# Start addresses of the large on-chip buffers moved to multiples of 512 bytes in a two-block fp32 kernel

**Trace summary.** How to read it: one execution, slowest core, us unless ns; L and a number is a source line. 1 busy time by engine, 2 the same in 40 slices (tenths; PEclk the granted TensorE clock), 3 DMA queues, 4 the chain that set the end, 5 groups by cost and what they waited for, 6 DMA issues and landing times.

```text
span 3201.4 us, 33344 instructions
## 1 busy us (share of the span) xinstructions
PE 2975.1 (93%) x14369; PEld 2438.5 (76%) x14369; DVE 1397.3 (44%) x1924; ACT 992.4 (31%) x1234; POOL 91.4 (3%) x96
## 2 busy tenths in 40 slices
PE   6999998589999987999997899999999998899997
PEld 5878777478877766888785688888888886688886
DVE  4345246733532565323364533234333364544234
ACT  3322332233233222213344432224222253342122
POOL 0010000100100001000100000000000010000000
PEclk9999999799999988999999999999999999999999
DMA  5122111222121202322531123222232351123222
GB/s 188 66 90 75 66 66 54 69 92 77 55 92 43 90 27 100 106 92 92 118 94 42 66 93 107 102 95 94 104 106 92 109 104 53 66 79 114 97 92 79
DMA packets 40659, 275.84 MB, mean 86 GB/s; under 512 B 5492, under 2 KB 5682, under 8 KB 8768
## 3 DMA queue, kind: packets, MB, share of 16 engines
q1 hardware_dynamic: 35136, 253.77, 23.3%
q0 software_dynamic: 4560, 16.27, 2.3%
q10 hardware_dynamic: 816, 3.67, 0.3%
HBM read 269.50 MB, written 2.10 MB: 85 GB/s over the span
## 4 chain that ended last, share of the span: by engine, by line
PE 85%; DVE 9%; ACT 4%; issue 1%; DMA 0%; ACTq 0%; DVEq 0%; POOLq 0%
PE G L350 14%; PE G L352 14%; PE G L351 14%; PE G L362 11%; PE G L364 11%; PE G L363 11%; DVE w_lo L1281 2%; PE A L595 1%; ACT w_hi L906 1%; PE A L496 1%; PE A L834 1%; PE A L812 1%; ACT work L1230 1%; PE A L822 1%; PE A L610 1%
## 5 line engine op out<-in xcount | busy, mean ns | idle before, releaser
L1281 DVE TENSOR_TENSOR w_lo<-raw,w_hi 128x2048 fp32r<-128x2048 f32 x236 | 536.8, 2275 | 865.5 <-ACT w_hi L906 864.7
L350 PE MATMUL G<-xT_hi,w_hi 128*128 128x512 f32 (+1 forms) x2272 | 865.8, 381 | 27.3 <-DVE xT_lo L1322 8.8
L351 PE MATMUL G<-xT_lo,w_hi 128*128 128x512 f32 (+1 forms) x2272 | 855.9, 377 | 0.0
L352 PE MATMUL G<-xT_hi,w_lo 128*128 128x512 f32 (+1 forms) x2272 | 855.8, 377 | 0.0
L906 ACT ACTIVATE w_hi<-raw 128x2048 fp32r<-128x2048 f32 x236 | 447.4, 1897 | 988.3 <-PE G L364 538.2
L350 PEld LDWEIGHTS G<-xT_hi,w_hi 128*128 128x128 f32 x2272 | 432.1, 190 | 119.8 <-issue 19.7
L352 PEld LDWEIGHTS G<-xT_hi,w_lo 128*128 128x128 f32 x2272 | 432.2, 190 | 77.6
L351 PEld LDWEIGHTS G<-xT_lo,w_hi 128*128 128x128 f32 x2272 | 432.3, 190 | 74.5
L362 PE MATMUL G<-w_hi,h_hi 128*128 128x512 f32 x704 | 279.5, 397 | 0.0
L364 PE MATMUL G<-w_hi,h_lo 128*128 128x512 f32 x704 | 278.9, 396 | 0.0
L363 PE MATMUL G<-w_lo,h_hi 128*128 128x512 f32 x704 | 278.8, 396 | 0.0
(11 more groups left out here) (270 smaller groups left out, 3002.5 us busy)
## 6 DMA issues: line engine op xcount, KB each, us to landing
raw<-in_stream SPq DMA_DIRECT2D x240, 1024.0 KB, 4.9
lnr<-in_ln_rows POOLq DMA_DIRECT2D x6, 1024.0 KB, 5.4
row<-in_rows POOLq DMA_DIRECT2D x6, 512.0 KB, 8.1
fA<-in_mem POOLq DMA_DIRECT2D x2, 1024.0 KB, 7.6
x<-in_x ACTq DMA_DIRECT2D x1, 2048.0 KB, 10.7
out<-x SPq DMA_DIRECT2D x4, 512.0 KB, 2.6
shift_t<-work POOLq DMA_DIRECT2D x32, 62.0 KB, 13.8
cst<-in_const ACTq DMA_DIRECT2D x1, 1474.0 KB, 13.8
```

Source lines behind the costliest of these rows:

```text
L350: mm(o, a, hi[:, c, at:at + n], start=start and own_start, stop=False, **k)
L351: mm(o, a, lo[:, c, at:at + n], start=False, stop=False, **k)
L352: return mm(o, wl[:, col:col + P], hi[:, c, at:at + n], start=False, stop=stop, **k)
L1281: tt(w_lo[:, s, 0:nk, :], raw[:, r, 0:nk, :], w_hi[:, s, 0:nk, :].bitcast(F32), ALU.subtract).then_inc(lo_done, 1)
```

**Timings so far.**

| | value |
|---|---|
| profiled execution | 3203.17 us, span 3201.4 us |
| PE busy | 2975.1 us (93%) |
| DVE, ACT, POOL busy | 1397.3 us (44%), 992.4 us (31%), 91.4 us (3%) |
| weight stream queue (q1) | 23.3% of 16 engines' span |
| chain that ended last | PE 85%, DVE 9%, ACT 4%, issue 1%, DMA 0% |
| mean granted TensorE clock | 0.976 of full speed |
| matmuls of 512 columns with `xT` or `w` moving (L350 to L352, L362 to L364) | 3 x (1952 + 384) |
| matmuls of 512 columns with `h`, `mixT` or `y` moving (L362 to L364) | 3 x (704 + 256 + 192) |
| one block's transfer `raw<-in_stream`, issue to landing | 4.9 us |

**Task.**

```python
def hybrid_layer(x, mem, ...):
    proj = rmsnorm(x, pre_g) @ w_in                  # 512x1024 @ 1024x6664
    ...                                              # four mixers, 4 x 512 wide
    y = jnp.concatenate([y_ret, y_ssd, y_sb, y_mem], axis=-1) @ w_out
    return x + rmsnorm(y, post_g)

def second_block(x, ...):
    for l in range(DEPTH):
        x = layer_norm(ALPHA * x + 0.5 * swiglu(x, ...), ...)    # 1024 -> 2816 -> 1024
        proj = x @ w_in[l]
        ...                                          # pooling, convolution, attention
        x = layer_norm(ALPHA * x + y, ...)
        x = layer_norm(ALPHA * x + 0.5 * swiglu(x, ...), ...)
```

**Modification.** No instruction is added or removed; only start addresses change. A pad of 92 words (368 bytes) stands ahead of `ident`, and every large buffer behind it then starts at a multiple of 512 bytes of its partition, so before the change `ident` started 144 bytes past such a multiple. By the sizes of the buffers `x`, `xT`, `raw`, `w_hi` and `w_lo` also started 144 bytes past one before; `fA` to `mixT_lo` of region `one` 352 bytes; `lnr`, `cst2`, `work` of region `two` 336 bytes; `qkv`, `bm`, `y2` and `h` of region `two` 240 bytes. The small buffers (statistics, taps, rows, `small`) move behind the large ones of their region, and the statistics to an address above both regions.

```diff
+BELOW_RS = 28164
...
+        sb("to_512_bytes", [P, 92])
         ident = sb("ident", [P, N0])
         x = sb("x", [P, TILES, D])
         xT_hi = sb("xT_hi", [P, DCH, SEQ], F32R)
...
         w_lo = sb("w_lo", [P, 2, KB, BC], F32R)
-        rs_v = sb("rs_v", [P, 16])
-        rs_r = sb("rs_r", [P, 16])
-        rs_t = sb("rs_t", [P, 16])
-        stats = sb("stats", [P, 16, 6])
-        mean_var = sb("mean_var", [P, 16, 2])
+        with ExitStack() as over:
+            sb("below_rs", [P, BELOW_RS], on=over)
+            rs_v = sb("rs_v", [P, 16], on=over)
+            rs_r = sb("rs_r", [P, 16], on=over)
+            rs_t = sb("rs_t", [P, 16], on=over)
+            stats = sb("stats", [P, 16, 6], on=over)
+            mean_var = sb("mean_var", [P, 16, 2], on=over)
         one = ExitStack()
-        cst = sb("cst", [P, N1], on=one)
-        row = sb("row", [P, ROW1], on=one)
-        conv = sb("conv", [P, 8, 5], on=one)
-        wdt = sb("wdt", [P, 8, 8], on=one)
-        wdt_hi = sb("wdt_hi", [P, 8, 8], F32R, on=one)
-        wdt_lo = sb("wdt_lo", [P, 8, 8], F32R, on=one)
         fA = sb("fA", [P, 4, 512], on=one)
...
-        small = sb("small", [P, 12, 32], on=one)
...
         mixT_lo = sb("mixT_lo", [P, 4, SEQ], F32R, on=one)
+        cst = sb("cst", [P, N1], on=one)
+        row = sb("row", [P, ROW1], on=one)
+        conv = sb("conv", [P, 8, 5], on=one)
+        wdt = sb("wdt", [P, 8, 8], on=one)
+        wdt_hi = sb("wdt_hi", [P, 8, 8], F32R, on=one)
+        wdt_lo = sb("wdt_lo", [P, 8, 8], F32R, on=one)
+        small = sb("small", [P, 12, 32], on=one)
         one.close()
...
         lnc = sb("lnc", [P, 3 * DEPTH, 2, 8], on=two)
+        sb("to_512", [P, 24], on=two)
```

**Forecast.** TensorE was taken to bound the kernel; 77 us from 7008 matmuls and 62 us from 3456, perhaps 5 to 10 us from narrower ones, less waits and clock, left about 132 us: 3070 us, range 3045 to 3180 us.

**Outcome.** Change in run time: -0.43%.

The changed kernel took 3188.54 us, the median of 5 runs (3185.87 to 3191.06), against 3202.52 us before (5 runs, 3201.52 to 3203.57). The ratio is 0.9957, 95% interval 0.9943 to 0.9972: faster by 14.0 us, or 0.43%. The forecast was 3070 us with a range of 3045 to 3180 us.

The account below looks back on a forecast made before the run.

Parts of the forecast that it names:

- The bound on TensorE: Whole kernel: TensorE busy for 93% of the span, on the last-ending chain for 85%, mostly streaming 512-column matmuls.
- The step that failed: 512-column matmuls: aligned operands give 215 to 217 ns a step; 7008 save 77 us, 3456 save 62 us.
- Two stretches with two offsets: TensorE's stream: 226.7 ns a matmul with xT and w at 144 bytes, 234.0 ns with h at 240.
- the faster stretch: Matmuls of xT and w, both taken at 144 bytes past 512: twelve in 2.72 us, 226.7 ns each.
- The rival in the prediction: 512-column matmuls: only operands at 240 or 352 bytes gain, 25 us, 3177 us; no chance of its own given.
- to a denser stream: TensorE's stream: a lower granted clock, with waits at starts of units, gives a little of the gain back.
- The statistics' new place: Moved statistics buffers: their place or a lower clock costs some microseconds if matmul distance follows stage kind; 3210 us.
- the slow side: Whole kernel: matmul distance follows the kind of stage, not the address; 3210 us; chance of slower 0.02.
- The 5 to 10 us hoped for: Narrower matmuls on TensorE: they may add 5 to 10 us to the saving.

Follow-up runs that it names:

- one program: The changed kernel with its first 512-column matmul of one unit near 1265 us issued 104 times more: 3208.88 us, ratio 1.0014.

**Why the prediction was wrong in size, and where the gain comes from.**

**The main cause of the measured gain.** Before the change, h, y2 and mixT, stationary in 3456 of the 10464 matmuls of 512 columns, started at 224 and 352 bytes past a multiple of 512, and the w that moves over all but 96 of them at 128 (compiled addresses; the account ahead has 240, 352 and 144, and calls h, mixT and y the moving ones). Such a pair cost 233 to 234 ns from start to start; pairs that start at the same place cost 226.7 ns. The change put all at 0, which made every pair equal. The 3401 of these matmuls that ran at full clock in both traces gained 22.8 us, and all others at full clock 0.0. What counts is that they are equal: with all large buffers at 224 the kernel took 3189.61 us and kept 226.7 ns. With nothing but two pads that bring mixT, y2 and h to the 128 of w, it took 3191.24 us (ratio 0.9956, that of the full change 0.9957). With w alone moved to 224, both kinds of matmul went to 233.3 ns and the kernel to 3238.93 us (one run).

**The bound on TensorE was right.** Its matmuls carry 84% of the chain after, 85% before, and no other engine or queue took over. DMA (4.9 to 4.8 us a block), VectorE (1397.3 to 1396.3 us busy) and ScalarE gained next to nothing.

**The step that failed.** The prediction took most of the excess over 512 columns at 2.4 GHz (213.3 ns), some 11 of 13.4 ns and 18 of 20.7 ns, as a cost of rows that start off a memory boundary, and expected 215 to 217 ns on one. For the 7008 matmuls between xT and w that was 77 us, and it came to nothing: they took 226.7 ns with both at 128 before, with both at 0 after and with both at 224. For the 3456 others the sum had 62 us, 18 ns each; some 7 ns each came, 22.8 us. The 13.4 ns is a cost of these matmuls that none of the three common starts changed; what it is made of wasn't tried. Two stretches with two offsets can't tell an absolute address from a difference. In the faster stretch both operands lay at the same offset, and that was to be seen before. So was that six matmuls with h at its slow place took 226.7 ns each near 2206 us, where a small buffer at that same place moved over it.

The Trainium skill, in "TensorE: Matmul & The Clock Gate", section "Back-to-back issue gap", gives N / 2.4 + 2.5 ns for an isolated gap at full clock, 216 ns for 512 columns. This kernel's stream, with a weight load for each matmul, isn't that case: it took 226.7 ns where both starts agree, and the measurement decides.

**The rival in the prediction** said that the excess of the faster stretch is the usual cost of such matmuls, and that only those with an operand at 240 or 352 bytes gain, 3456 times 7.3 ns, 25 us, 3177 us. It had the right matmuls and nearly the right size, 22.8 us. But it tied the gain to the place of an operand that it took to be the moving one, and not to the difference between two starts. The 3188.54 us lie above its 3177 us mostly by the clock.

**What took 8 us of it back was the clock.** The prediction named a lower granted clock as something that comes back "to a denser stream", among small losses. It took 8.4 us, over a third of the 22.8, and the denser stream alone doesn't bring it on. The first neighbourhood attention was reached 504.3 us after the clock's last return to full, in the kernel before 509.3 us after it, and ran 23.9 us at 1.2 GHz where the kernel before had 3.4 us: 400 matmuls of it took 98.2 us, not 90.9. Right ahead of it, from 1720 to 1740 us, TensorE's matmuls were busy for 14.91 of 20 us before and 14.92 after. With 5.9 us of added matmuls near 1265 us the distance was 510.2 us, the stretch vanished, and the kernel took 3184.46 us, where 3194.4 us was expected if the stretch had stayed. At a mean clock near 0.976, that of the kernel before, the alignment is worth some 25 us (19.0 measured against its own reference and 5.9 added). What makes this stage fall to half clock stays open: at the same attention a layer later, a long stretch stands at 915.9 us from the last return and none at 916.1 us.

**The other misses were small.** The statistics' new place, feared on the slow side, cost nothing: the kernel with the two pads alone, which leaves them where they were, took the same time within the intervals. The 5 to 10 us hoped for in the 256-column matmuls didn't come, as they stay at 120 ns from start to start.

**What to carry to other kernels.**

Where matmuls of 512 columns stream back to back, compute the start of both operands within 512 bytes and make them the same; which value it is made no difference among 0, 128 and 224. A few words of padding were worth 7 ns in 234, 3% of each such matmul. Before reading an effect as one of absolute place, look for a stretch in the same trace where both operands share a place that isn't aligned. A gain of half a per cent has to be read against the granted clock of each stretch: a kernel that comes to a sparse stage a few microseconds earlier can lose a third of its gain there, or win it back, with no instruction to blame.

**What the runs showed of the hardware.**

- The cost is in the difference of two addresses. Steps of 512 columns: 226.7 ns at equal offsets, 233 to 234 ns where all pairs of a stream differ by 96 or by 224 bytes, and 230 to 236 ns in the kernel that mixes differences from 32 to 192. The Trainium skill, in "TensorE: Matmul & The Clock Gate", section "Step-by-step: what each phase is for", calls the two SBUF read connections of TensorE, for the moving operand and for the weight load, independent. Here the pace of a stream depended on how the two starts lay to each other (226.7 ns against 230 to 236), which two connections without influence on each other don't explain. Whether they interfere or something else does stays open.
- For 256 columns the sign turns round: 119.9 ns at equal offsets, 116.7 to 118.4 ns with w at 224 and xT at 0.
- Stages with many short matmuls and waits can hold full clock or lose it for 24 to 27 us when they are reached a little earlier or later. The distance to the last return to full clock sorts eight traces at the first attention (504 to 508 us with the long stretch, 509 to 528 without), but not by its length at the second: 31.8 and 915.9 us with it, 32.3, 872.1 and 916.1 us without. Ten runs of one program split five to five, some 10 us apart.
